# Adding expert rows onto the residual in DRAM, instead of storing them and gathering them later

## What was changed

The last stage and the block store are replaced. `ys` and its zero fills are gone. x2 in DRAM gets 128 spare rows; a new table `slot_to` holds, for each slot, the row of x2 that it belongs to, and for an empty slot a spare row of its own partition (token numbers in the input table start at 1, so 0 marks an empty slot). After each block GpSimd issues an indirect DMA that adds the rows of y onto the rows of x2 in DRAM, and waits for its landing before it goes on; ScalarE writes the next y only after that landing. GpSimd's stream is now: gather of block b+1, add of block b-1. The last stage loads all 16 tiles of x2 into 16 buffers at once and only normalises them; its loops are written out.

```diff
@@ routing
-            dve.tensor_scalar(all_blocks[:, 1:2], usedf[:], -1.0, float(NBLK), ALU.mult, ALU.add)
...
-            dve.tensor_copy(slot_of[:], sf[:])
...
-            dve.tensor_copy(slot_tok[:, 0:NBLK], pS[:, 0:NBLK])
             dve.tensor_copy(slot_w[:, 0:NBLK], pS[:, NBLK:2 * NBLK])
+            dve.tensor_scalar(held, pS[:, 0:NBLK], 0.0, spare[:], ALU.is_equal, ALU.mult)
+            st.done(dve.tensor_scalar(tokf, pS[:, 0:NBLK], -1.0, None, ALU.add))
+            dve.tensor_scalar(slot_tok[:, 0:NBLK], tokf, 0.0, None, ALU.max)
+            dve.tensor_tensor(slot_to[:, 0:NBLK], tokf, held, ALU.add)
@@ experts, sync
-            sp.wait_ge(s_zero, 1)
-            used = sp.value_load(all_blocks[0:1, 0:1], min_val=NE, max_val=NBLK - 1)
-            with sp.Fori(used, NBLK) as b:
-                sp.dma_start(ysr[bass.ds(b, 1)].rearrange("o p d -> (o p) d"), zero[:]).then_inc(s_fill, 16)
...
@@ experts, gpsimd
-            pool.memset(zero[:], 0.0).then_inc(s_zero, 1)
+            def add(b):
+                pool.tensor_copy(to[:, 0:1], slot_to[:, bass.ds(b, 1)]).then_inc(s_to, 1)
+                pool.wait_ge(s_to, b + 1)
+                pool.wait_ge(s_y, b + 2)
+                pool.sem_inc(s_asked, 1)
+                pool.indirect_dma_start(out=scratch["x2"], out_offset=bass.IndirectOffsetOnAxis(
+                                            ap=to[:, 0:1].bitcast(U32), axis=0),
+                                        in_=y[:], in_offset=None, compute_op=ALU.add).then_inc(s_added, 16)
+                pool.wait_ge(s_added, 16 * b + 16)
+
             gather(0)
             used = pool.value_load(all_blocks[0:1, 0:1], min_val=NE, max_val=NBLK - 1)
-            with pool.Fori(0, used) as b:
+            pool.wait_ge(s_T, 2)
+            gather(1)
+            with pool.Fori(1, used) as b:
                 pool.wait_ge(s_T, 2 * b + 2)
                 gather(b + 1)
+                add(b - 1)
+            add(used - 1)
@@ experts, scalar
                 act.wait_ge(s_D, b + 2)
-                act.wait_ge(s_yo, 16 * b + 16)
+                act.wait_ge(s_added, 16 * b)
                 act.activation(y[:], pD[:].rearrange("p a b -> p (a b)"), ACT.Identity,
                                scale=slot_w[:, bass.ds(b, 1)]).then_inc(s_y, 1)
-                act.wait_ge(s_y, b + 2)
-                act.dma_start(ysr[bass.ds(b, 1)].rearrange("o p d -> (o p) d"), y[:]).then_inc(s_yo, 16)
@@ combine (NB = 4 result buffers)
+            for t in range(NT):
+                sp.dma_start(acc[:, t], rows(scratch["x2"], t)).then_inc(s_x[t], 16)
+                if t == 0:
+                    sp.dma_start(gain[:], io["final_norm_g"]).then_inc(s_c, 16)
...
+            dve.wait_ge(s_c, 16)
+            for t in range(NT):
+                u = t % NB
                 dve.wait_ge(s_sd, t + 1)
-                dve.reciprocal(rs[:, u:u + 1], sd[:, u:u + 1]).then_inc(s_rs, 1)
+                dve.reciprocal(rs[:, t:t + 1], sd[:, t:t + 1]).then_inc(s_rs, 1)
                 dve.wait_ge(s_rs, t + 1)
...
+                if t >= NB:
+                    dve.wait_ge(s_o[u], 16 * (t // NB))
+                dve.scalar_tensor_tensor(res[:, u], acc[:, t], rs[:, t:t + 1], gain[:], ALU.mult, ALU.mult).then_inc(s_r, 1)
...
+            for t in range(NT):
+                act.wait_ge(s_x[t], 16)
+                act.activation(junk[:], acc[:, t], ACT.Square, accum_out=ss[:, t:t + 1]).then_inc(s_sq, 1)
                 act.wait_ge(s_sq, t + 1)
...
+                act.activation(sd[:, t:t + 1], ss[:, t:t + 1], ACT.Sqrt, scale=1.0 / D, bias=eps[:]).then_inc(s_sd, 1)
+                if t >= 1:
+                    store(t - 1)
+            store(NT - 1)
@@ build
-               "x2": dram("x2", S, D), "h3": dram("h3", S, D), "ys": dram("ys", NCOL * P, D)}
+               "x2": dram("x2", S + P, D), "h3": dram("h3", S, D)}
```

More of the change, by code:

```diff
@@ L1456, in chunk_place, with routing @@
     return raw[:, c].rearrange("p (k n) -> p k n", k=4 if c < 4 else 2)
-def routing(nc, io, logits, slot_tok, slot_w, slot_of, first_block, last_block, n_blocks, all_blocks, raw, w_hi, w_lo):
+def routing(nc, io, logits, slot_tok, slot_w, slot_to, first_block, last_block, n_blocks, all_blocks, raw, w_hi, w_lo):
     ctx = ExitStack()
@@ L1477, in routing @@
         token = sb("token", [P, NT])
+        spare = sb("spare", [P, 1])
         tg = sb("tg", [P, NT, NG])
@@ L1509, in _ @@
             sp.dma_start(count[:], io["count"]).then_inc(s_cnt, 16)
-            for dst, src in ((tri, "tri"), (ones, "ones"), (before, "before"), (token, "token")):
+            for dst, src in ((tri, "tri"), (ones, "ones"), (before, "before"), (token, "token"), (spare, "spare")):
                 sp.dma_start(dst[:], io[src]).then_inc(s_c, 16)
@@ L1896, in _, with combine @@
             each_block(pe, body)
-def combine(nc, io, scratch, slot_of, out):
+def combine(nc, io, scratch, out):
+    NB = 4
     ctx = ExitStack()
@@ L1906, in combine @@
         eps = sb("eps", [P, 1])
[L1907 to L1911, removed]
+        acc = sb("acc", [P, NT, D])
+        res = sb("res", [P, NB, D])
         junk = sb("junk", [P, D], BF16)
-        ss, sd, rs = sb("ss", [P, 2]), sb("sd", [P, 2]), sb("rs", [P, 2])
+        ss, sd, rs = sb("ss", [P, NT]), sb("sd", [P, NT]), sb("rs", [P, NT])
         s_c, s_eps = sem("gain"), sem("eps")
[L1915 to L1921, removed]
+        s_x = [sem("x%d" % t) for t in range(NT)]
+        s_sq, s_sd, s_rs, s_r = (sem(n) for n in ("squares", "deviation", "rstd", "result"))
+        s_o = [sem("o%d" % u) for u in range(NB)]
+        rows = lambda ap, t: ap[t * P:(t + 1) * P]
         block = ctx.enter_context(nc.Block())
@@ L1992, in _, with store @@
             act.wait_ge(s_eps, 1)
-            def square(t, u):
-                act.wait_ge(s_acc, t + 1)
-                act.activation(junk[:], acc[:, u], ACT.Square, accum_out=ss[:, u:u + 1]).then_inc(s_sq, 1)
-                act.wait_ge(s_sq, t + 1)
[L1998 to L2016, removed]
-            store(NT - 2, 0)
-            store(NT - 1, 1)
-            for u in range(2):
-                act.wait_ge(s_o[u], 16 * NT // 2)
+            def store(t):
+                act.wait_ge(s_r, t + 1)
+                act.dma_start(rows(out, t), res[:, t % NB]).then_inc(s_o[t % NB], 16)
+            for t in range(NT):
+                act.wait_ge(s_x[t], 16)
+                act.activation(junk[:], acc[:, t], ACT.Square, accum_out=ss[:, t:t + 1]).then_inc(s_sq, 1)
+                act.wait_ge(s_sq, t + 1)
+                act.activation(sd[:, t:t + 1], ss[:, t:t + 1], ACT.Sqrt, scale=1.0 / D, bias=eps[:]).then_inc(s_sd, 1)
+                if t >= 1:
+                    store(t - 1)
+            store(NT - 1)
+            for u in range(NB):
+                act.wait_ge(s_o[u], 16 * NT // NB)
 def halves(a):
@@ L2057, in tables @@
     out["before"] = np.broadcast_to(e[None, :] < e[:, None], (P, NE, NE)).astype(np.float32)
-    out["token"] = (np.arange(NT)[None, :] * P + n[:, None]).astype(np.float32)
+    out["token"] = (np.arange(NT)[None, :] * P + n[:, None] + 1).astype(np.float32)
+    out["spare"] = (S + 1 + n[:, None]).astype(np.float32)
     return out
@@ L2121, in build @@
         slot_w = sb(kept, "slot_w", [P, NCOL])
-        slot_of = sb(kept, "slot_of", [P, 2 * NT], I32)
+        slot_to = sb(kept, "slot_to", [P, NCOL], I32)
         first_block = sb(kept, "first_block", [1, NE], I32)
@@ L2125, in build @@
         n_blocks = sb(kept, "n_blocks", [1, NE], I32)
-        all_blocks = sb(kept, "all_blocks", [1, 2], I32)
+        all_blocks = sb(kept, "all_blocks", [1, 1], I32)
         with ExitStack() as ctx:
@@ L2135, in build @@
             w_lo = sb(ctx, "expert_lo", [P, NCK, CW], F32R)
-            phase(routing, logits, slot_tok, slot_w, slot_of, first_block, last_block, n_blocks, all_blocks, raw, w_hi, w_lo)
-            phase(experts, scratch, slot_tok, slot_w, first_block, last_block, n_blocks, all_blocks, raw, w_hi, w_lo)
-        phase(combine, scratch, slot_of, out)
+            phase(routing, logits, slot_tok, slot_w, slot_to, first_block, last_block, n_blocks, all_blocks, raw, w_hi, w_lo)
+            phase(experts, scratch, slot_tok, slot_w, slot_to, first_block, last_block, n_blocks, all_blocks, raw, w_hi, w_lo)
+        phase(combine, scratch, out)
 def kernel(**inputs):
```

48 lines of the change are left out of this document (7 added, 41 removed).

## The program it belongs to

```python
def expert_block(args):                      # a block of 128 rows of one expert
    xb, e = args
    return (silu(xb @ w_gate[e]) * (xb @ w_up[e])) @ w_down[e]
ys = lax.map(expert_block, (xs, blk_e)).reshape(P, D)
out = jnp.zeros((T, D), h.dtype).at[slot_tok].add(ys * slot_w[:, None])
x = x + out                                  # x2 below is x before this line
return rmsnorm(x, final_norm_g)
```

## Baseline

| | us |
|---|---|
| median of three runs | 2504.13 (2502.18 to 2509.46) |
| profiled execution, first to last instruction | 2504.9 |
| busy: PE, DVE, ACT, POOL | 2146.1, 1248.2, 1009.9, 160.6 |
| stage routing, about | 1411 to 1469 |
| stage experts, about | 1469 to 2384 |
| stage combine, about | 2384 to 2505 |

### One profiled run, no edit

The page is one execution under the profiler, slowest core; times in us unless marked ns, Lnnn a source line. Parts: engine busy times, 40 slices in busy tenths (PEclk is TensorE's granted clock), DMA queues, the critical chain, the costliest instruction groups (busy, mean ns, idle before and its releaser), DMA issues. The chain is left out here.

```text
span 2504.9 us, 32948 instructions
## 1 busy us (share of the span) xinstructions
PE 2146.1 (86%) x11404; PEld 1831.7 (73%) x11405; DVE 1248.2 (50%) x1504; ACT 1009.9 (40%) x1406; POOL 160.6 (6%) x260
## 2 busy tenths in 40 slices
PE   7967999944998877999999449999999999999900
PEld 6855777734886866888888348888888888888800
DVE  3444655557011562333333455656866646656545
ACT  4543222113010453343333305645766646556421
POOL 0000000000000000000000000000000000000043
PEclk9987999967999898999999669999999999999955
DMA  3753111046343432222221335776987757757777
GB/s 110 234 207 126 51 59 43 31 165 227 124 136 131 152 118 81 74 76 79 81 75 51 146 127 203 306 271 252 386 333 278 293 217 288 302 207 298 305 277 276
DMA packets 121258, 450.54 MB, mean 180 GB/s; under 512 B 12784, under 2 KB 35824, under 8 KB 100720
## 3 DMA queue, kind: packets, MB, share of 16 engines
q1 hardware_dynamic: 76096, 296.58, 32.6%
q0 software_dynamic: 27600, 85.47, 10.1%
q10 hardware_dynamic: 17504, 67.71, 6.6%
HBM read 357.44 MB, written 92.28 MB: 180 GB/s over the span
## 5 line engine op out<-in xcount | busy, mean ns | idle before, releaser
L1795 DVE TENSOR_TENSOR expert_lo<-expert_raw,expert_hi 128x2048 fp32r<-128x2048 f32 x188 | 421.8, 2284 | 36.8 <-ACT expert_hi L1740 36.8
L1740 ACT ACTIVATE expert_hi<-expert_raw 128x2048 fp32r<-128x2048 f32 x186 | 346.0, 1912 | 17.0 <-ACT ex_y L1777 17.0
L61 PE MATMUL ex_pD<-expert_hi,ex_hT_lo 128*128 128x512 f32 x392 | 159.0, 406 | 0.0
L61 PE MATMUL ex_pG<-expert_hi,ex_xT_lo 128*128 128x512 f32 x392 | 155.9, 398 | 1.6 <-DVE ex_xT_lo L1800 1.6
L62 PE MATMUL ex_pG<-expert_lo,ex_xT_hi 128*128 128x512 f32 x392 | 155.6, 397 | 0.0
L63 PE MATMUL ex_pG<-expert_hi,ex_xT_hi 128*128 128x512 f32 x392 | 155.5, 397 | 0.0
L63 PE MATMUL ex_pD<-expert_hi,ex_hT_hi 128*128 128x512 f32 x392 | 155.3, 396 | 0.0
L62 PE MATMUL ex_pD<-expert_lo,ex_hT_hi 128*128 128x512 f32 x392 | 155.0, 395 | 0.0
L1814 DVE TENSOR_TENSOR ex_hm<-ex_sil,ex_pUa 128x256 f32<-128x256 f32 x49 | 20.6, 420 | 224.7 <-PE ex_pUa L63 223.1
L61 PE MATMUL ex_pUb<-expert_hi,ex_xT_lo 128*128 128x256 f32 x392 | 113.7, 290 | 0.0
L62 PE MATMUL ex_pUb<-expert_lo,ex_xT_hi 128*128 128x256 f32 x392 | 110.3, 281 | 0.0
(11 more groups left out here) (358 smaller groups left out, 5465.0 us busy)
## 6 DMA issues: line engine op xcount, KB each, us to landing
expert_raw<-in_w_gate SPq DMA_DIRECT2D x64, 1024.0 KB, 6.4
expert_raw<-in_w_up SPq DMA_DIRECT2D x64, 1024.0 KB, 8.9
expert_raw<-in_w_down SPq DMA_DIRECT2D x64, 1024.0 KB, 8.2
ys<-ex_y ACTq DMA_DIRECT2D x49, 512.0 KB, 8.4
z<-ff_z ACTq DMA_DIRECT2D x16, 1024.0 KB, 5.0
fb_z<-z SPq DMA_DIRECT2D x16, 1024.0 KB, 5.3
ff_xs<-in_x SPq DMA_DIRECT2D x16, 512.0 KB, 3.6
cv_xs<-in_x SPq DMA_DIRECT2D x16, 512.0 KB, 3.4
```

The lines of the kernel that those rows point to most:

```text
L61: pe.matmul(out, lhsT=a_lo, rhs=b_hi, start=first, stop=False, skip_group_check=True)
L1740: act.activation(w_hi[:, c], raw[:, c], ACT.Copy).then_inc(s_hi, 1)
L1795: dve.tensor_tensor(w_lo[:, c], raw[:, c], w_hi[:, c], ALU.subtract).then_inc(s_lo, 1)
```

## Timing with the edit

The kernel now needs 2.9% less time.

Median of four runs after 2431.26 us (2427.48 to 2437.38), of four before beside them 2503.15 (2498.92 to 2509.46): ratio 0.971, 95% interval 0.969 to 0.973. Forecast 2439, own range 2430 to 2450.

| part of the span | predicted | measured |
|---|---|---|
| all ahead of routing (code not touched) | 0 | -2.6 |
| routing | +0.3 | -0.1 |
| start of experts, until the second block's gate | -0.9 | +0.1 |
| expert blocks from there | +3 | -8.8 |
| hand-over: end of the last y to the last stage's first load | +3 | +9.5 |

The account below looks back on a forecast made before the run. TensorE was taken to bound the expert blocks (18.2 us each), a loop of latencies the last stage. Terms -0.6 (routing and start), +3 (blocks), +3 (hand-over), -70.1 (last stage) sum to -64.7: 2504.1 to 2439 us, own range 2430 to 2450.

Parts of the forecast that it names:

- Last stage: Final normalising stage: set by DMA bytes, 17.3 MB at 400 GB/s plus ends, 50.2 us instead of 120.3, so -70.1.
- The best end of the range (48.3): Last stage: the lower bound of its time, 48.3 us, if the DMA engines run at 418 GB/s.
- Rival C: Last stage: not bound by bytes but keeps the old 288 GB/s, 67 us, so 2456 in all; chance 0.12.
- One sign: Last stage: ScalarE's idle time would be ended by loads, not by VectorE; no size given.
- Hand-over: From the last y to the last stage: add lands in 5.5 us, next stage starts 1.0 later, +3 us.
- The next stage's SyncE starts 1.0 after that: Hand-over: the last stage's SyncE starts 1.0 us after the last landing, as it did behind the store before.
- Expert blocks: Over the 49 blocks: removed stores and fills give nothing, one more read per add stalls the run of five, +3 us.
- Rival A: Expert blocks: adds clog the DMA engines, 5 us each against a store's 1.25, +23 us, 2459 in all; chance 0.12.
- Rival B: Expert blocks: GpSimd's cycle, landing plus 3.0 us, becomes the bound; 2622 at a landing of 19; chance 0.10.
- its point (15.2): Expert blocks: the add's landing in us above which GpSimd's cycle exceeds 18.2 and every block pays.
- the gather's copy must still wait for TensorE, not for its own add: Expert blocks, GpSimd: a sign that the next gather's index copy waits for TensorE; gather at most 1 or 2 us late.
- Start: Start of the expert stage: the 0.95 us zero fill ahead of gather 0 goes, and TensorE waits for that gather, -0.9.

Follow-up runs that it names:

- experiment 5: Routing and experts of the kernel before with the changed kernel's last stage, expert rows left out of the sum; 2430.60 us, ratio 0.9694 to the kernel before.
- experiment 6: The kernel before with four buffers instead of two in its last stage and loops written out, bytes unchanged; 2472.64 us, ratio 0.9873.
- experiment 10: Changed kernel with last stage moved into the experts' block, plus scaling in place without result buffers and the root's table loaded early; 2424.73 us, ratio 0.9679.
- Experiment 8: The changed kernel with every block's rows added a second time, onto unread scratch memory, and waits for both adds; 2459.23 us, ratio 0.982.
- experiment 7: The changed kernel with each block's indirect DMA overwriting x2's rows instead of adding to them; 2433.18 us in one execution.

## Review

### Why the prediction was right, and where it was not

- **Last stage, 50.2 predicted, 47.1 measured.** The mechanism is shown (latency before, bytes after; experiments 5, 6 and 10). The size was 3 off because I took 400 GB/s, between two windows, where the stage ran at 419, and added first landing, last store and end in full to a stream that overlaps them in part. The best end of the range (48.3) was the better guess. Rival C (288 GB/s stay) fell by the window. One sign did not come as named: past the first rows ScalarE's idle time was ended by VectorE (12.0 us), which waited for stores (12.9), not by loads; it was the same limit seen from the other end.
- **Hand-over, +3 predicted, +9.5 measured.** Mis-sized term. The landing was right (5.5, measured 6.0, y to issue 0.8 more). "The next stage's SyncE starts 1.0 after that" was the failed step: it carried over the delay behind a ScalarE store, although the engine that ends last is now GpSimd, which drains for 5.0 us before the engines meet. From the landing to the first load it was 6.4 us, not 1.0. The drain stood in the trace of before, hidden.
- **Expert blocks, +3 predicted, -8.8 measured.** The stall of 3 did not come: the creep was 0.7 an expert (0.6), and it ended in 0.9 us of waits of ScalarE's, none of TensorE's. Some 8.2 (0.17 to 0.18 a block) were in no step: I put the place of the new tile `to` at nothing without a reason. The other 0.6 is the block beside the zero fills: that they cost TensorE nothing was not quite so. Rival A's price an add was twice too high (5 against 2.65). Experiment 8 meets its sum with two adds, but by GpSimd's loop as well as by the engines, so it does not confirm rival A's working.
- **Rival B.** The landing stayed at 11.5 at most, under its point (15.2). But "the gather's copy must still wait for TensorE, not for its own add" was wrong in 30 blocks. It did not follow from my own numbers: a landing of 12, with 11 us until the gather's turn, makes the gather 1 us late, and in the run it is late by 1.1. With a landing of 8.9 (experiment 7) it is on time in 46 blocks. It was harmless by the 9 us behind it.
- **Start.** The gather came 0.9 us earlier relative to the stage's start, as predicted; but TensorE's granted clock was 0.50 until 1484 (1.2 GHz), 3.4 us into the first gate, 0.70 until 1488 and then full, where before it was 0.57 in the gate's first 4 us and full behind them. So the first gate took 8.3 us for 7.2, and gave the gain back. Why the clock rose later is open.
- **Sum.** Two errors of 6.5 and -11.8 us cancel in part. That the result came 8 below 2439, inside the range of 2430 to 2450, is luck in the small terms as well as sense in the large one; 2.6 us of the span's difference lies in code that nobody touched. It is scatter between executions: routing's first load is issued at 1405.3 to 1414.1 us in the traces of eleven of these kernels, and all ahead of it is the same in them.

### What to carry to other kernels

When a change makes another engine the last to finish a stage, look in the trace for what that engine does between its last work and the meeting point: it was free while hidden. Before paying for fewer bytes with a new mechanism, see what deeper buffers alone give: here 29 of 73 us. And compare tile addresses before and after an edit: a tile of 8 bytes made 49 blocks 8 us faster. And when an experiment meets a rival's time, look in its trace for the rival's waits before calling it confirmed.

### What was not expected of the hardware

- Matmuls of 256 columns (up) took 0.114 us each when the transposed rows and the weights start at the same place modulo 64 bytes, and 0.118 when they are 32 apart (2.73 and 2.84 for 24); gate's, with 512 columns, 0.233 in both.
- At the end of the stage in which it issued indirect DMAs, GpSimd drained for 1.9 to 10.0 us, and was through 8.9 to 12.1 us after the start of the last one.
- An indirect add in DRAM of 128 rows of 4 KB: issue 1.96 us (plain 1.34, gather 1.00), landing 6.0 alone and 10.7 in the median (plain 3.3 and 8.9), 2.65 us of the 16 engines (store 1.28).
- The DMA engines carried 419 GB/s over 20 us with reads and writes mixed.
